# Expert 3's gate weights loaded in three pieces during routing, in rooms that are dead by then

## The chip, the core and the metric

The kernel runs on one core of a Trainium2 chip. The metric is the device time of one execution in microseconds, as the median of several runs. The core's engines are TensorE (PE, with its weight loads as PEld), VectorE (DVE), ScalarE (ACT), GpSimd (POOL) and SyncE (SP). SP computes nothing in this kernel; it issues loads, in the order of its program, and waits on semaphores in between.

## What is computed

One step of a one-layer decoder for 512 prompt tokens and 64 sample tokens: a mixer with sparse attention and pooling, then a mixture of experts, then a final norm. The change concerns the experts:

```python
xt = xn.reshape(-1, 1024)                       # 576 tokens
g_sel = argmax(xt @ w_router_group + b)         # one of 4 groups
top_v, top_i = top_k(expert logits in group, 2) # 2 of its 8 experts
for each of the 32 experts e, for its tokens x:
    hb = silu(x @ w_exp_gate[e]) * (x @ w_exp_up[e])   # 1024 -> 512
    y  = (hb @ w_exp_down[e]) * weight                 # 512 -> 1024
h = h + sum of the two rows y of each token
y_out = rms_norm(h, final_norm_g)
```

Each expert has three matrices of 2048 KB in float32 (gate, up, down), 96 blocks of weights in all, and each is read once.

## The kernel before

**Memory.** One tensor, `arena`, holds everything on chip; tiles are names for columns of it, and rooms are used again when what they held is dead. The weights of the experts have three sets of rooms: set 0 (`wg[0]`, `wu[0]`, `wd[0]`), set 1 and set 2 (`wg2`, `wu2[0]`, `wu2[1]`, `wd[2]`). Expert c uses set c mod 3. Sets 0 and 1 have gate and up side by side, so that one product of 512 columns covers half of both (line 1063); in set 2 they lie apart, and two products of 256 columns stand in its place (lines 1060 and 1061).

**Order of SP.** While the output projection and routing run, SP issues gate 0, up 0, down 0, gate 2, the two halves of `w_out`, and gate 1. After the output projection (`h_done`) it issues up 1 and down 1 (lines 538 and 521); after the normalised tokens are stored (`s_xst`, lines 540 and 541) up 2 in two halves (542, 543); after the rows of expert 1 have been gathered (`xg_in`) down 2; then the final norm's gain `fgrow` (547). Expert 3 uses the rooms of expert 0. Its gate and up are loaded in halves (line 555): the first when PE is through with the first half of expert 0's products (`first_half`), the second when it is through with all of them (`gu_done`). Down 3 follows when expert 0's down products are done (`y_done`). From expert 4 on `load_six` does the same with whole matrices: gate and up of expert c wait for the gate and up products of expert c - 3, down of expert c for its down products. Gate 4 (line 517) so waits for expert 1.

**PE.** After the logits (`route`, whose last `r_done` makes five) PE waits for the ranks of the tokens, multiplies the one-hot rows with them for the list of each expert's tokens, and goes on to the experts. For each: turn the gathered rows (line 1047), gate and up products, turn of the next expert's rows, turn of h (1073), down products (1080). PE begins the next expert's gate and up as soon as its weights have come (`s_gu`, `part_in`).

**The others.** VectorE works out routing in tiles `t32` (six of 160 columns); its line 1686 makes `onehot`, and its `flag_ready` comes when the largest number of tokens of an expert is known, the last use of `t32`. GpSimd stores the normalised tokens (`xn2`, line 1925), gathers the rows of each expert (line 1801) and scatters its results to `y_d` (line 1805); at the end it gathers the two rows of each token from `y_d` (lines 1966 and 1798), VectorE adds them, and `final` multiplies with `fgrow`.

Of the kernel before, what the change touches and what calls it, by code (L numbers as in the profile page):

```python
# [13 lines left out]
P = 128  # L14
D = 1024
KD = D // P
# [9 lines left out]
TILES = 5  # L26
# [8 lines left out]
NE = EG * EPG  # L35
DE = D // 2
KE = DE // P
CAP = 64
# [89 lines left out]
def program(nc, consts, where, x_prompt, x_sample, cache_k, cache_v, cache_idx_k, state_pool, page_table,  # L128
# [24 lines left out]
    with ctx:  # L153
        AW = 53200
# [8 lines left out]
        def at(off, *dims, rows=P):  # L163
            n = int(np.prod(dims))
            assert off + n <= AW, (off, dims)
            v = arena[0:rows, off:off + n]
            if len(dims) == 2:
                return v.rearrange("p (a b) -> p a b", b=dims[1])
            if len(dims) == 3:
                return v.rearrange("p (a b c) -> p a b c", b=dims[1], c=dims[2])  # L170
            return v
# [5 lines left out]
        def bank(b, n=512, rows=slice(0, P), at0=0):  # L177
            return psum[rows, b * 512 + at0:b * 512 + at0 + n]
# [3 lines left out]
        XNT = 4160  # L182
# [19 lines left out]
        ss3, rt3, rstd3 = stats[:, 50:55], stats[:, 55:60], stats[:, 20:25]  # L202
# [3 lines left out]
        o = SMALL  # L206
# [23 lines left out]
        o = ZA + P * 9  # L230
# [6 lines left out]
        o = ZA  # L237
# [3 lines left out]
        o = PR  # L241
# [3 lines left out]
        o = PR  # L245
# [8 lines left out]
        o = ZB  # L254
# [32 lines left out]
        o = SMALL  # L287
        SG = o
        sgB = [at(o + k * NT, NT) for k in range(KD)]
        assert SG + KD * NT <= GAR  # L290
        o = GAR + 4 * NT
# [2 lines left out]
        g2row, wr = at(W2D + D, D), at(W2D + 2 * D, KD, P); o += 4 * D  # L294
        assert W2D + 2 * D >= ZB and KD * P == D
        resid = at(o, TILES, D); o += TILES * D
        fgrow = at(where["newcausal"][0], D)
        assert where["newcausal"][0] >= BANDS + 4 * DE and where["newcausal"][0] + D <= where["tri"][0]
        RT = o
        t32 = [at(o + j * 160, TILES, NE) for j in range(6)]; o += 960  # L300
        gmax, least, top1, top2, vdf, vex, gw, s1, s2, w1, w2, w_lo, w_hi, r1, r2, w_early, w_late = (at(o + j * TILES, TILES) for j in range(17)); o += 17 * TILES
        ghot, gsh, gex = (at(o + j * TILES * EG, TILES, EG) for j in range(3)); o += 3 * TILES * EG
        ab = at(o, 80).bitcast(BF16).rearrange("p (t e) -> p t e", e=NE); o += 80
# [2 lines left out]
        lastb = at(o, NE // 2).bitcast(BF16); o += NE // 2  # L306
        pmax = at(o, TILES); o += TILES
        flag = arena[:, o:o + 1].bitcast(I32); o += 1
        assert o <= AW - 512, o
        o = SG + 128 + 5 * D  # L310
        rbias = at(o, EG + NE); o += EG + NE
        lg = at(o, TILES, EG + NE); o += TILES * (EG + NE)
# [4 lines left out]
        wg2 = at(XNT, KD, DE)  # L317
        o = SG + 128
# [4 lines left out]
        wu2 = [at(BANDS, 4, DE), at(GAR, 4, DE)]  # L323
        o = SG
        trib = at(o, 64).bitcast(BF16); o += 64
        oneb = at(o, 64).bitcast(BF16); o += 64
        xg = [at(o + s * D, 512) for s in range(2)]; o += 2 * D
        xT = [at(o + s * 512, KD // 2, P) for s in range(2)]; o += 1024
        sg = [at(o + s * 512, DE // 2) for s in range(2)]; o += 1024
        hb = [at(o + s * 512, DE // 2) for s in range(2)]; o += 1024  # L330
        hT = [at(o + s * 256, KE // 2, P) for s in range(2)]; o += 512
        yo = [at(W1 - D + s * 512, 512) for s in range(2)]
        onehot = at(SG + 128 + 4 * D, TILES, 2, CAP)
        assert TILES * 2 * CAP <= D and 2 * CAP == P
        sidx2 = arena[:, o:o + 2].bitcast(I32); o += 2
        sidx = [sidx2[:, s:s + 1] for s in range(2)]
# [5 lines left out]
        wg = [at(b, KD, DE) for b in (W0, W1)]  # L342
        wu = [at(b + 4096, KD, DE) for b in (W0, W1)]
# [27 lines left out]
            sl_done smx_done sex_done srec_done spv_done son_done sot_done sot_ev knew_ev att_all  # L371
            g_done raw_ev gs_done gate_ev br_ev m_done h_done h_add sq2 rt2 rs2 xs2_r x2t x2e xn2_r r_done r_add
            gexp_in gexp_out tri_ready a_ready rank_done flag_ready zero_st zero_w dest_ready sc_st
            y_comb sq3 rt3 rs3 fin_ready y_out part_in sidx_set oh_ready tok_done tok_out sidx_in dvc plc passed first_half""").split()}
        s_x = [sem(f"x_in{i}") for i in range(TILES)]
        s_y = [sem(f"y_rows_in{i}") for i in range(TILES)]
        s_res = sem("resid_in")
# [5 lines left out]
        s_xst = [sem(f"xn2_stored{s}") for s in range(2)]  # L383
        M = [{n: sem(f"{n}{s}") for n in
              ("xg_in xt_done xt_ev gu_done silu h_ready "
               "ht_done ht_ev y_done y_ev y_st").split()} for s in range(2)]

        s_gu = [sem(f"gate_up_in{j}") for j in range(3)]
# [50 lines left out]
        def _(sp):  # L439
# [61 lines left out]
            u_v = w_exp_up[0].rearrange("e (p k) n -> e p (k n)", k=KD)  # L501
            d_v = w_exp_down[0].rearrange("e (q p t) n -> e p q (t n)", q=2, t=KE // 2)

            def flat(t):
                return t.rearrange("p k n -> p (k n)")
# [14 lines left out]
            def load_down(e, j):  # L520
                sp.dma_start(by_half(wd[j]), d_v[bass.ds(e, 1), :, :].squeeze(0)).then_inc(s_wd[j], 16)
# [15 lines left out]
            sp.wait_ge(S["h_done"], TILES)  # L537
            sp.dma_start(flat(wu[1]), u_v[1]).then_inc(s_gu[1], 16)
            load_down(1, 1)
            sp.wait_ge(s_xst[0], 48)  # L540
            sp.wait_ge(s_xst[1], 32)
            sp.dma_start(flat(wu2[0]), u_v[2, :, 0:4 * DE]).then_inc(s_gu[2], 16)
# [1 line left out]
            sp.wait_ge(M[1]["xg_in"], 16)  # L544
            load_down(2, 2)
            sp.wait_ge(S["late_in"], 80)
            sp.dma_start(fgrow, final_norm_g.unsqueeze(0).to_broadcast([P, D])).then_inc(S["late_in"], 16)
            for half in range(2):
                if half:
                    sp.wait_ge(M[0]["gu_done"], 1)  # L550
                else:
                    sp.wait_ge(S["first_half"], 1)
                ks = slice(4 * half, 4 * half + 4)
                for w, v in ((wg[0], g_v), (wu[0], u_v)):
                    sp.dma_start(flat(w[:, ks, :]), v[3, :, 4 * half * DE:4 * (half + 1) * DE]).then_inc(s_gu[0] if half else S["part_in"], 16)
            sp.wait_ge(M[0]["y_done"], 1)
            load_down(3, 0)
            load_six(0, skip=4)
# [3 lines left out]
            for s in range(2):  # L562
                m = M[1 - s]
                n = (NE - 5 + s) // 2 + 1
                sp.wait_ge(m["gu_done"], n)
                if s:
                    sp.wait_ge(S["part_in"], 64)
                for half in range(2):
                    ks = slice(4 * half, 4 * half + 4)
                    for w, v in ((wg[s], g_v), (wu[s], u_v)):  # L570
                        sp.dma_start(flat(w[:, ks, :]), v[NE - 2 + s, :, 4 * half * DE:4 * (half + 1) * DE]).then_inc(s_gu[s] if half else S["part_in"], 16)
                sp.wait_ge(m["y_done"], n)
                load_down(NE - 2 + s, s)

            sp.wait_ge(S["flag_ready"], 1)
            over = sp.value_load(flag[0:1, 0:1], min_val=0, max_val=NT)
# [17 lines left out]
        def _(pe):  # L594
# [452 lines left out]
                    last = pe.transpose(bank(0, P, at0=t * P), xg[s][:, t:KD // 2 * (P - 1) + t + 1:KD // 2], ident)  # L1047
                last.then_inc(m["xt_done"], 1)

            def gate_up(m, s, n, j=0, halves=None, first=False):  # L1050

                pe.wait_ge(m["xt_ev"], n + 1)
                for k in range(KD):
                    if halves and k == 4:
                        pe.wait_ge(s_gu[j], halves)
                    x_k = xT[s][:, k % 4, CAP * (k // 4):CAP * (k // 4) + CAP]
                    for q in range(2):
                        rows, cut = slice(CAP * q, CAP * q + CAP), slice(256 * q, 256 * q + 256)
                        if j == 2:
                            pe.matmul(bank(2 + s, 256, rows), x_k, wg2[:, k, cut], start=(k == 0), stop=(k == KD - 1), skip_group_check=True)  # L1060
                            last = pe.matmul(bank(2 + s, 256, rows, 256), x_k, wu2[k // 4][:, k % 4, cut], start=False, stop=(k == KD - 1), skip_group_check=True)  # L1061
                        else:
                            last = pe.matmul(bank(2 + s, 512, rows).rearrange("p (w n) -> p w n", w=2), x_k,  # L1063
                                             wgu[j][:, :, DE * k + 256 * q:DE * k + 256 * q + 256], start=(k == 0), stop=(k == KD - 1))
                    if first and k == 3:
                        last.then_inc(S["first_half"], 1)
                last.then_inc(m["gu_done"], 1)
# [17 lines left out]
            def expert(i, c, last=False, first=False):  # L1085
                s, j = c % 2, c % 3
                m, n, use = M[s], 3 * i + c // 2, 2 * i + c // 3 + 1
                if last:
                    pe.wait_ge(S["part_in"], 64 + 32 * s)
                    gate_up(m, s, n, j, GU_STEP[j] * use)  # L1090
                else:
                    if first and c == 3:
                        pe.wait_ge(S["part_in"], 32)
                    pe.wait_ge(s_gu[j], GU_STEP[j] * use)
                    gate_up(m, s, n, j, first=first and c == 0)
                if not (last and s):
                    turn_x(M[1 - s], 1 - s, n + s)
                turn_h(m, s, n)
                pe.wait_ge(s_wd[j], 16 * use)
                down(m, s, n, j)  # L1100
# [306 lines left out]
        def _(dve):  # L1407
            chain = [0]

            def link(ins):  # L1410

                chain[0] += 1
                ins.then_inc(S["dvc"], 1)
                dve.wait_ge(S["dvc"], chain[0])
# [267 lines left out]
            link(dve.tensor_tensor(t32[2], rank, t32[4], ALU.mult))  # L1682
            dve.tensor_reduce(r1, t32[1], AX, ALU.add)
            link(dve.tensor_reduce(r2, t32[2], AX, ALU.add))
            for k, r in enumerate((r1, r2)):
                ins = dve.tensor_tensor(onehot[:, :, k, :], iota[:, 0:CAP].unsqueeze(1).to_broadcast([P, TILES, CAP]),
                                        r.unsqueeze(2).to_broadcast([P, TILES, CAP]), ALU.is_equal)
# [361 lines left out]
```

## Time and profile before

| | us |
|---|---|
| median of 3 runs | 1079.64 (1079.25 to 1081.33) |
| span of the profiled execution | 1078.2 |
| PE busy | 948.8 (88%) |
| DVE busy | 338.8 (31%) |
| ACT busy | 201.7 (19%) |
| POOL busy | 196.8 (18%) |

The profile is one execution of the program. Its times are microseconds from the first instruction. "Busy" is the time in which an engine had at least one instruction running; products on PE are pipelined, so a busy PE is not one at its peak. DMA transfers run on 16 engines, which serve a hardware queue (SP's loads) and a software queue (GpSimd's gathers, scatters and stores). The chain that ended last follows each wait back to what released it.

### The profile page before, as it was taken

The numbers are of one execution on the slowest core, as the hardware profiler recorded it, in microseconds if no ns is written. First come the engines' busy times: TensorE is split into PE (matmuls) and PEld (weight loads), VectorE is DVE, ScalarE is ACT, GpSimd is POOL, SyncE is SP. The second block draws the span as 40 slices with busy tenths as digits, with TensorE's granted clock in tenths as the row PEclk, the third lists the DMA queues.
The fourth block names the chain that finished last, engine by engine and source line by source line (L and its number), as shares of the span: only waits on it lengthen the run. The fifth ranks groups of instructions, "written<-read, shape, count | busy, mean of one in ns | idle before, by whom it ended". The sixth has DMA issues, their size and how long they took to land.

```text
span 1078.2 us, 12247 instructions
## 1 busy us (share of the span) xinstructions
PE 948.8 (88%) x4745; PEld 534.2 (50%) x4745; DVE 338.8 (31%) x756; ACT 201.7 (19%) x446; POOL 196.8 (18%) x296
## 2 busy tenths in 40 slices
PE   7989999999999999999998999888888877877870
PEld 6644444777676566774553544424334243432420
DVE  3269999965441111330135000000000000000016
ACT  3143110223343334001121000000000000000012
POOL 2740650100001200000231112201111111111122
PEclk9999999999999999999999999999899999999995
DMA  9920211430203832934038999999999999999986
GB/s 341 395 97 1 78 57 68 153 149 18 79 1 138 265 145 69 359 153 156 40 131 322 423 424 422 423 419 426 423 422 424 422 426 421 425 425 423 418 341 208
DMA packets 53690, 283.82 MB, mean 263 GB/s; under 512 B 8684, under 2 KB 9552, under 8 KB 33031
## 3 DMA queue, kind: packets, MB, share of 16 engines
q1 hardware_dynamic: 42807, 246.24, 57.0%
q0 software_dynamic: 10784, 36.97, 9.4%
q8 instruction: 29, 0.48, 0.2%
q14 instruction: 14, 0.11, 0.0%
q10 hardware_dynamic: 56, 0.01, 0.0%
HBM read 267.41 MB, written 23.17 MB: 270 GB/s over the span
## 4 chain that ended last, share of the span: by engine, by line
PE 55%; DMA 26%; DVE 3%; ACT 2%; issue 2%; SPq 1%; POOL 0%; POOLq 0%; ACTq 0%; DVEq 0%
DMA arena<-in_w_exp_up 24%; PE psum L788 11%; PE psum L957 6%; PE psum L626 5%; PE psum L975 5%; PE psum L1063 4%; PE psum L1060 4%; PE psum L1061 4%; PE psum L1080 3%; PE psum L909 1%; DMA y_d<-arena 1%; PE psum L875 1%; PE psum L837 1%; PE psum L859 1%; PE psum L999 1%
## 5 line engine op out<-in xcount | busy, mean ns | idle before, releaser
L1063 PE MATMUL psum<-arena 128*64 128x512 f32 x704 | 164.1, 619 | 28.9 <-DMA arena<-in_w_exp_up 28.2
L1080 PE MATMUL psum<-arena 128*64 128x512 f32 x512 | 116.9, 597 | 17.7 <-ACT arena L1365 17.7
L788 PE MATMUL psum<-arena 128*128 128x288 f32 x480 | 124.6, 412 | 0.0
L1063 PEld LDWEIGHTS psum<-arena 128*64 128x64 f32 x704 | 54.8, 143 | 136.2 <-issue 101.6
L788 PEld LDWEIGHTS psum<-arena 128*128 128x128 f32 x480 | 88.4, 190 | 30.3 <-issue 8.1
L1734 DVE TENSOR_TENSOR arena<-arena,psum 128x256 f32<-128x256 f32 x32 | 13.5, 421 | 274.7 <-ACT arena L1361 274.7
L1361 ACT ACTIVATE arena<-psum 128x256 f32<-128x256 f32 x32 | 12.3, 383 | 402.8 <-PE psum L1063 270.5
L626 PE MATMUL psum<-arena 128*128 128x512 f32 x192 | 84.5, 594 | 0.2 <-ACT arena L1232 0.2
L1080 PEld LDWEIGHTS psum<-arena 128*64 128x64 f32 x512 | 40.4, 136 | 72.1 <-issue 71.4
L1060 PE MATMUL psum<-arena 128*64 128x256 f32 x320 | 56.8, 413 | 15.3 <-DMA arena<-in_w_exp_up 15.3
L1742 DVE COPY arena<-psum 128x512 f32<-128x512 f32 x31 | 21.4, 692 | 152.2 <-PE psum L1080 152.2
L1945 POOL CAST arena<-arena 128x1 int32 x30 | 5.5, 183 | 316.8 <-DVE arena L1742 316.8
L957 PE MATMUL psum<-arena 128*128 128x288 f32 x256 | 62.2, 406 | 0.0
L626 PEld LDWEIGHTS psum<-arena 128*128 128x128 f32 x192 | 35.7, 190 | 42.8 <-issue 41.7
L975 PE MATMUL psum<-arena 128*128 128x512 f32 x128 | 55.8, 593 | 1.1 <-issue 1.1
L1139 ACT COPY arena<-psum 128x512 f32<-128x512 f32 (+6 forms) x106 | 46.8, 490 | 50.4 <-PE psum L848 29.3
L1061 PE MATMUL psum<-arena 128*64 128x256 f32 x320 | 55.7, 405 | 0.0
L957 PEld LDWEIGHTS psum<-arena 128*128 128x128 f32 x256 | 48.6, 190 | 13.4
L1060 PEld LDWEIGHTS psum<-arena 128*64 128x64 f32 x320 | 27.3, 145 | 32.4 <-DMA arena<-in_w_exp_up 21.4
L1805 POOL DMA_INDIRECT y_d<-arena x32 | 34.2, 1069 | 38.6 <-POOL arena L1945 27.4
L1496 DVE MAX8 arena<-arena 64x8 f32<-64x1032 f32 x32 | 39.3, 1227 | 1.0
L1801 POOL DMA_INDIRECT arena<-xn_d,arena x32 | 33.3, 1042 | 30.5 <-POOL arena L1939 25.9
(291 smaller groups left out, 1090.0 us busy)
## 6 DMA issues: line engine op xcount, KB each, us to landing
arena<-in_w_exp_down SPq DMA_DIRECT2D x32, 2048.0 KB, 36.9
arena<-in_w_exp_gate SPq DMA_DIRECT2D x29, 2048.0 KB, 32.3
arena<-in_w_exp_up SPq DMA_DIRECT2D x19, 2048.0 KB, 37.2
arena<-in_w_exp_up SPq DMA_DIRECT2D x26, 1024.0 KB, 33.4
arena<-in_w_in SPq DMA_DIRECT2D x7, 2048.0 KB, 8.8
y_d<-arena SPq DMA_DIRECT2D x1, 8192.0 KB
arena<-in_w_exp_gate SPq DMA_DIRECT2D x6, 1024.0 KB, 13.9
arena<-in_x_prompt SPq DMA_DIRECT2D x8, 512.0 KB, 8.2
```

Source lines behind the costliest of these rows:

```text
L626: last = pe.matmul(bank(b, n, slice(0, r)), lhs, w[:, k, 0:n], start=(k == 0), stop=(k == KD - 1))
L788: last = pe.matmul(bank(2 + n % 2 if n < SAMPLE_G else 2, HN), ring[slot % 2][:, k, m * P:(m + 1) * P], xnT[:, k, HN * hh:HN * hh + HN], s ...
L957: last = pe.matmul(bank(b, HN), w[:, 4 * br + k, m * P:(m + 1) * P], src[:, k, tc], start=(k == 0), stop=(k == 3))
L975: last = pe.matmul(bank(4 + 2 * (i % 2) + half), sgA[k][:, i * P:(i + 1) * P], ring[(R_OUT + half) % 2][:, k, :], start=(k == 0), stop=(k ...
L1060: pe.matmul(bank(2 + s, 256, rows), x_k, wg2[:, k, cut], start=(k == 0), stop=(k == KD - 1), skip_group_check=True)
L1061: last = pe.matmul(bank(2 + s, 256, rows, 256), x_k, wu2[k // 4][:, k % 4, cut], start=False, stop=(k == KD - 1), skip_group_check=True)
L1063: last = pe.matmul(bank(2 + s, 512, rows).rearrange("p (w n) -> p w n", w=2), x_k, wgu[j][:, :, DE * k + 256 * q:DE * k + 256 * q + 256], ...
L1080: last = pe.matmul(bank(4 + s, 512, slice(64 * half, 64 * half + 64)), hT[s][:, k % 2, CAP * (k // 2):CAP * (k // 2) + CAP], wd[j][:, k, 5 ...
L1139: last = act.copy(out, src(b))
L1496: link(dve.max(s8, from_))
L1801: pool.indirect_dma_start(xg[s], None, xn2_d, bass.IndirectOffsetOnAxis(ap=sidx[s], axis=0), bounds_check=2 * NT - 1, oob_is_err=False).th ...
L1805: pool.indirect_dma_start(y_halves, bass.IndirectOffsetOnAxis(ap=syid[s], axis=0), yo[s], None, bounds_check=2 * FIRST - 1, oob_is_err=Fal ...
```

## The change

The gate of expert 3 no longer goes to `wg[0]`, where it has to wait for expert 0, but to three pieces `wg3`, in rooms of their own: 4 of its 8 row blocks (1024 KB) behind the tiles `xT` of the expert phase, where the normalised tokens' transposes were; 2 (512 KB) in a dead stretch of constants, where `fgrow` lay; 2 (512 KB) at the end of the arena, where `t32` now lies.

- SP issues the second piece behind down 1 without a wait, the first when all logits are done (`r_done`), both ahead of up 2, and the third behind down 2, after waits for the zero fill of `y_d` (`fill_out`) and for the flag.
- `fgrow` moves to the room of `wg2`, and its load from behind down 2 to the end, behind down 31.
- Only up 3 is still loaded in halves behind `first_half` and `gu_done`.
- On PE expert 3 runs in the form of set 2, two products of 256 columns in place of one of 512, and waits for the pieces (`part_in`, `extra_in`, `s_gu`).
- The tiles `xg`, `xT`, `sg` and `hb` move closer together, `onehot` shares its room with `sg` and `hb`, and VectorE waits for a store of the normalised tokens (`s_xst[1]`) ahead of it.

```diff
-        fgrow = at(where["newcausal"][0], D)
+        fgrow = at(XNT, D)
-        t32 = [at(o + j * 160, TILES, NE) for j in range(6)]; o += 960
+        LATE_ROOM = AW - 1024
+        t32 = [at(LATE_ROOM + j * 160, TILES, NE) for j in range(6)]
...
-        xg = [at(o + s * D, 512) for s in range(2)]; o += 2 * D
-        xT = [at(o + s * 512, KD // 2, P) for s in range(2)]; o += 1024
-        sg = [at(o + s * 512, DE // 2) for s in range(2)]; o += 1024
-        hb = [at(o + s * 512, DE // 2) for s in range(2)]; o += 1024
+        xg = [at(o + s * 512, 512) for s in range(2)]; o += D
+        xT = [at(o + s * 512, KD // 2, P) for s in range(2)]; o += D
+        onehot = at(o, TILES, 2, CAP)
+        sg = [at(o + s * 256, DE // 2) for s in range(2)]; o += 512
+        hb = [at(o + s * 256, DE // 2) for s in range(2)]; o += 512
+        wg3 = [at(o, 4, DE), at(where["newcausal"][0], 2, DE), at(LATE_ROOM, 2, DE)]; o += 2 * D
...
             load_down(1, 1)
+            sp.dma_start(flat(wg3[1]), g_v[3, :, 4 * DE:6 * DE]).then_inc(S["extra_in"], 16)
+            sp.wait_ge(S["r_done"], TILES)
+            sp.dma_start(flat(wg3[0]), g_v[3, :, 0:4 * DE]).then_inc(S["part_in"], 16)
             sp.wait_ge(s_xst[0], 48)
             sp.wait_ge(s_xst[1], 32)
...
             sp.wait_ge(S["late_in"], 80)
-            sp.dma_start(fgrow, final_norm_g.unsqueeze(0).to_broadcast([P, D])).then_inc(S["late_in"], 16)
+            sp.wait_ge(S["fill_out"], 32)
+            sp.wait_ge(S["flag_ready"], 1)
+            sp.dma_start(flat(wg3[2]), g_v[3, :, 6 * DE:]).then_inc(s_gu[0], 16)
             for half in range(2):
...
-                for w, v in ((wg[0], g_v), (wu[0], u_v)):
-                    sp.dma_start(flat(w[:, ks, :]), v[3, :, 4 * half * DE:4 * (half + 1) * DE]).then_inc(s_gu[0] if half else S["part_in"], 16)
+                sp.dma_start(flat(wu[0][:, ks, :]), u_v[3, :, 4 * half * DE:4 * (half + 1) * DE]).then_inc(s_gu[0] if half else S["part_in"], 16)
...
                 load_down(NE - 2 + s, s)
+            sp.wait_ge(M[1]["gu_done"], NE // 2 - 1)
+            sp.dma_start(fgrow, final_norm_g.unsqueeze(0).to_broadcast([P, D])).then_inc(S["late_in"], 16)
...
-                        if j == 2:
-                            pe.matmul(bank(2 + s, 256, rows), x_k, wg2[:, k, cut], start=(k == 0), stop=(k == KD - 1), skip_group_check=True)
-                            last = pe.matmul(bank(2 + s, 256, rows, 256), x_k, wu2[k // 4][:, k % 4, cut], start=False, stop=(k == KD - 1), skip_group_check=True)
+                        if j == 2 or third:
+                            if third:
+                                gate = wg3[0][:, k, cut] if k < 4 else wg3[k // 2 - 1][:, k % 2, cut]
+                                up = wu[0][:, k, cut]
+                            else:
+                                gate, up = wg2[:, k, cut], wu2[k // 4][:, k % 4, cut]
+                            pe.matmul(bank(2 + s, 256, rows), x_k, gate, start=(k == 0), stop=(k == KD - 1), skip_group_check=True)
+                            last = pe.matmul(bank(2 + s, 256, rows, 256), x_k, up, start=False, stop=(k == KD - 1), skip_group_check=True)
...
-                    if first and c == 3:
+                    third = first and c == 3
+                    if third:
                         pe.wait_ge(S["part_in"], 32)
+                        pe.wait_ge(S["extra_in"], 16)
                     pe.wait_ge(s_gu[j], GU_STEP[j] * use)
-                    gate_up(m, s, n, j, first=first and c == 0)
+                    gate_up(m, s, n, j, first=first and c == 0, third=third)
...
             link(dve.tensor_reduce(r2, t32[2], AX, ALU.add))
+            dve.wait_ge(s_xst[1], 32)
             for k, r in enumerate((r1, r2)):
```

## Rows read from the trace of the kernel before

**Rows 1.** The page: GB/s moved by the DMA engines in 40 slices of 27 us.
```profile
GB/s 341 395 97 1 78 57 68 153 149 18 79 1 138 265 145 69 359 153 156 40 131 322 423 424 422 423 419 426 423 422 424 422 426 421 425 425 423 418 341 208
```

**Rows 2.** Expert loop as one window: busy per engine (count), clock, DMA share, GB/s.
```profile
690.00:1040.00 350.00, 285.92 (x1448) 128.26 (x1450) 25.27 (x46) 30.39 (x68) 54.24 (x89) 0.95 1.01 423
```

**Rows 3.** The chain that ended last, pieces: start, us, what.
```profile
691.73 36.68 DMA arena<-in_w_exp_up
...
972.07 36.56 DMA arena<-in_w_exp_up
```

**Rows 4.** SP's issues in order of time: start, us of the issue, line, transfer.
```profile
571.07 0.33 SPq L542 DMA_DIRECT2D arena<-in_w_exp_up  x1
...
580.63 0.38 SPq L521 DMA_DIRECT2D arena<-in_w_exp_down  x1
581.05 0.47 SPq L547 DMA_DIRECT2D arena<-in_final_norm_g  x1
585.02 0.33 SPq L555 DMA_DIRECT2D arena<-in_w_exp_gate  x1
...
588.84 0.56 SPq L555 DMA_DIRECT2D arena<-in_w_exp_up  x1
594.23 0.38 SPq L521 DMA_DIRECT2D arena<-in_w_exp_down  x1
601.10 0.33 SPq L517 DMA_DIRECT2D arena<-in_w_exp_gate  x1
```

**Rows 5.** Windows around the start of the experts, columns as in rows 2.
```profile
570.00:572.00 2.00, 2.00 (x28) 1.15 (x26) 1.66 (x7) 0.00 (x0) 0.90 (x2) 1.00 0.40 166
...
578.00:580.00 2.00, 0.80 (x3) 0.18 (x2) 1.69 (x13) 0.00 (x0) 0.78 (x1) 1.00 0.44 129
580.00:582.00 2.00, 1.23 (x8) 0.78 (x10) 1.66 (x11) 1.38 (x2) 0.35 (x2) 1.00 0.41 61
...
582.00:606.00 24.00, 22.14 (x104) 9.28 (x102) 1.81 (x5) 3.17 (x7) 3.33 (x5) 1.00 0.98 407
```

**Rows 6.** Issue to landing: gathers of 576.35 and 581.84, down 2, gate 4.
```profile
arena<-xn_d,arena POOLq DMA_INDIRECT x1, 3.4
...
arena<-xn_d,arena POOLq DMA_INDIRECT x1, 7.6
...
arena<-in_w_exp_down SPq DMA_DIRECT2D x1, 2048.0 KB, 9.2
...
arena<-in_w_exp_gate SPq DMA_DIRECT2D x1, 2048.0 KB, 10.8
```

**Rows 7.** The first gather on POOL and the first product of expert 0 on PE.
```profile
576.35 1.11 POOL L1801 DMA_INDIRECT arena<-xn_d,arena  x1 [4.26 <-DVE arena L1707]
...
581.34 7.09 PE L1063 MATMUL psum<-arena 128*64 128x512 f32 x32 [0.77 <-ACT arena L1357]
```

**Rows 8.** POOL's first memset behind the stores of xn2; the one-hot on DVE.
```profile
571.11 0.52 POOL L1929 MEMSET arena<- 128x512 f32 x1 [6.47 <-DMA xn_d<-arena]
...
571.85 0.89 DVE L1686 TENSOR_TENSOR arena<-arena 128x320 f32<-128x320 f32 x2
```

**Rows 9.** Gate and up products on PE: experts 1 and 3, then two later ones.
```profile
594.00 7.07 PE L1063 MATMUL psum<-arena 128*64 128x512 f32 x32
...
619.20 1.06 PE L1063 MATMUL psum<-arena 128*64 128x512 f32 x4
...
697.16 7.09 PE L1063 MATMUL psum<-arena 128*64 128x512 f32 x32 [2.23 <-DMA arena<-in_w_exp_up]
712.61 8.78 PE L1063 MATMUL psum<-arena 128*64 128x512 f32 x32 [2.65 <-DMA arena<-in_w_exp_up]
```

**Rows 10.** The tail: a window, the first gather of y, the last scatter.
```profile
1044.00:1046.00 2.00, 1.23 (x6) 0.72 (x8) 0.07 (x1) 0.37 (x1) 1.49 (x2) 1.00 0.30 59
...
1043.41 1.06 POOL L1966 DMA_INDIRECT arena<-y_d,arena  x1 [6.47 <-DMA y_d<-arena]
...
1050.36 2.04 POOL L1805 DMA_INDIRECT y_d<-arena  x1 [0.36 <-issue]
```

More of the change, by code:

```diff
@@ L308, in program @@
         flag = arena[:, o:o + 1].bitcast(I32); o += 1
-        assert o <= AW - 512, o
+        LATE_ROOM = AW - 1024
+        assert o <= LATE_ROOM, o
+        t32 = [at(LATE_ROOM + j * 160, TILES, NE) for j in range(6)]
         o = SG + 128 + 5 * D
@@ L326, in program @@
         oneb = at(o, 64).bitcast(BF16); o += 64
-        xg = [at(o + s * D, 512) for s in range(2)]; o += 2 * D
-        xT = [at(o + s * 512, KD // 2, P) for s in range(2)]; o += 1024
-        sg = [at(o + s * 512, DE // 2) for s in range(2)]; o += 1024
-        hb = [at(o + s * 512, DE // 2) for s in range(2)]; o += 1024
+        xg = [at(o + s * 512, 512) for s in range(2)]; o += D
[3 more added lines that the diff above has]
+        hb = [at(o + s * 256, DE // 2) for s in range(2)]; o += 512
+        assert o == SG + 128 + 3 * D
+        wg3 = [at(o, 4, DE), at(where["newcausal"][0], 2, DE), at(LATE_ROOM, 2, DE)]; o += 2 * D
         hT = [at(o + s * 256, KE // 2, P) for s in range(2)]; o += 512
         yo = [at(W1 - D + s * 512, 512) for s in range(2)]
-        onehot = at(SG + 128 + 4 * D, TILES, 2, CAP)
         assert TILES * 2 * CAP <= D and 2 * CAP == P
@@ L373, in program @@
             gexp_in gexp_out tri_ready a_ready rank_done flag_ready zero_st zero_w dest_ready sc_st
-            y_comb sq3 rt3 rs3 fin_ready y_out part_in sidx_set oh_ready tok_done tok_out sidx_in dvc plc passed first_half""").split()}
+            y_comb sq3 rt3 rs3 fin_ready y_out part_in sidx_set oh_ready tok_done tok_out sidx_in dvc plc passed first_half extra_in""").split()}
         s_x = [sem(f"x_in{i}") for i in range(TILES)]
@@ L1048, in turn_x, with gate_up @@
                 last.then_inc(m["xt_done"], 1)
-            def gate_up(m, s, n, j=0, halves=None, first=False):
+            def gate_up(m, s, n, j=0, halves=None, first=False, third=False):
                 pe.wait_ge(m["xt_ev"], n + 1)
```

## The prediction

> **What bounds the kernel now.** I read the page's slices first [rows 1]: from the middle of the span on, the DMA engines move some 420 GB/s in slice after slice, while the slices before that, routing and what leads to it, hold far less. One long window over the expert loop [rows 2] gives 423 GB/s at a DMA share of 1.01, with PE at 286 of 350 us. The chain of waits [rows 3] agrees: from 691.73 on its long pieces are landings of `w_exp_up`, 36 us each, down to the one issued at 972.07. So the stream of expert weights sets the end: whatever makes that stream start earlier, or takes bytes out of it, should move the end by as much. One block of 2048 KB is 2.10 MB and costs 2.10 / 423 = 4.96 us; a piece of 512 KB costs 1.24 us.
>
> The next question is where the stream begins to be without gaps. The list of SP's issues [rows 4] has the order, the 2 us windows [rows 5] the holes. There is a hole at 570 to 572 (share 0.40) and a second one from 578 to 582 (0.44 and 0.41), since up 2 is issued at 571.07 and down 2 only at 580.63, when expert 1's rows have been gathered. Behind them the share is 0.98 up to 606 [rows 5] and 1.01 in the expert loop. What is issued there is paced by PE: both halves of expert 3's gate and up follow expert 0's products (585.02, 588.84), down 3 follows expert 0's down products (594.23), gate 4 follows expert 1's gate and up products (601.10). PE takes 12.6 us per expert here (expert 1 starts at 594.00, expert 3 at 619.20, 25.2 us for two) [rows 9], three blocks take the queue 3 x 4.96 = 14.9 us, so from gate 4 on a backlog grows and the stream is bound by bytes alone.
>
> **What the change moves.** Expert 3's gate (2.10 MB) leaves the place after 585. 1.57 MB of it go behind down 1, into the hole before up 2; 0.52 MB take the place of the final gain's load, which has the same size and goes behind down 31. So the stretch between 583 and gate 4 carries 2.10 MB less, 4.96 us of DMA time.
>
> **How much of that reaches the end.** Only what makes gate 4 arrive earlier counts, and its issue at 601.10 is PE's doing. Now it lands 10.8 us after its issue [rows 6], at 611.9. Down 2, issued into an idle queue, landed 9.2 us after its issue [rows 6]. That gives two bounds for the queue after the change. If gate 4 finds an idle queue, it lands at 601.10 + 9.2 = 610.3: gain 1.6 us. If the end of down 3 covers its start, down 3 decides: its own queue is empty by then, since up 3 alone is ahead of it and 2.10 MB less, so it lands at 594.23 + 9.2 = 603.4, plus some 0.6 us for the gather and the scatter beside it (0.26 MB each at 423 GB/s, half of which I give to it), and gate 4 lands 4.96 us behind that, at 609.0: gain 2.9 us. I take 2.3, the middle, because down 3 is about to end when gate 4 is issued. The other 2 to 3 us of the 4.96 become idle time of the queue before 602: PE has to free the rooms. From gate 4 on every later landing moves by the same amount, as the bytes behind it are unchanged and the backlog grows.
>
> **What it costs ahead of expert 0.** PE's first expert waits for the gather issued at 576.35, which lands 3.4 us later [rows 6, 7]; its data move after up 2's, in the hole. With 1.57 MB (3.7 us) more in the queue and some 1.8 us of hole at 571 filled by them, up 2's data end about 1.9 us later than now, at 579.5 instead of 577.6, and the gather's start falls into busy engines. Lower bound: the two queues share the engines, the gather loses its own 0.26 MB once, 0.6 us. Upper bound of the likely case: it starts when up 2 is through, 1.9 us. The worst row is the gather issued at 581.84 under a full queue, 7.6 us to landing [rows 6], 4.2 us more. I take 1.3 us, between the first two, since the queue ahead of it is finite. All of it is paid in full: expert 0, expert 1 and with them the issue of gate 4 move by it. The gather of expert 1 moves likewise, and with it SP's wait ahead of down 2; that load and the last piece of the gate then stand in front of up 3, but with 2.10 MB less behind them they are done before down 3 is issued.
>
> On this point the Trainium skill speaks (DMA: Bandwidth & Descriptors, "Queues, rings and completion order"): each DMA engine goes round-robin between the queues that have work, a packet at a time, so a gather does not stand behind the weights. By that rule the delay is the lower bound, 0.6 us. This case's row of 7.6 us against 3.4 us speaks for more: 0.26 MB that only took turns would lose 0.6 us, not 4.2. The delay of 1.3 us stands on the rows alone.
>
> **The small terms.** The wait for the store of xn2 ahead of the one-hot on VectorE: GpSimd's memset at 571.11, which waits for both stores, had them landed, and the one-hot starts at 571.85 [rows 8], so at least 0.7 us of cover. Both stores travelled under a full queue already, so I take nothing; if they came 2 us later, ranks, tokens and the gather behind them on VectorE and GpSimd would lose some 1.3 us. The waits that SP gets are past when it reaches them: the last logits' wait lies under up 1 and down 1 in the queue, the wait for the flag ends some 0.1 us before or after expert 1's rows have come, and what stands behind it, up 3, waits for 585 anyway. Expert 3 in separate gate and up products: expert 2 already runs in that form, and PE's pace of 12.6 us, the mean of one expert in each form, is also that from expert 0 (581.34) to expert 1 (594.00) [rows 7, 9]; nothing, and what it would cost lies in the stretch where PE later waits for weights. The new waits of expert 3 on PE are for loads that land before 592, 27 us ahead. Other strides and other rooms of tiles: nothing.
>
> The final gain at the end: SP has issued everything by 1021, so 0.52 MB follow down 31. Between bounds: 1.24 us if it pushes the gathers of y (first at 1043.41, scatter behind them at 1050.36) by its whole length, nothing if it fits between: the engines stand nearly idle from 1044 to 1046 (share 0.30) [rows 10] until the gathers' data come. I take 0.2 us, near the lower end, because that hole is nearly as long as the load. It can't gain there; what it gave in the old place is in the 4.96 us above.
>
> **Sum.** 2.3 - 1.3 - 0.2 = 0.8 us earlier. The profiled span is 1078.2 us, the median 1079.64 us, so 1.4 us lie outside the span and I leave them. Span 1077.4, time **1078.8 us**. A measurement of this kernel can tell about 0.2% (2.16 us) from no change; 0.8 is below that. The bounds of this case alone: 2.9 - 0.6 - 0 = 2.3 faster, 1.6 - 1.9 - 1.2 = 1.5 slower, so 1077.3 to 1081.1.
>
> **Rivals.** First, *the gather is not in the way*: it takes turns with up 2 (0.6 us) and down 3 covers gate 4's start, 2.9 - 0.6 = 2.3 us, 1077.3. For it speaks the finite queue, against it the 7.6 us row. The rule of the skill named above makes the delay of this rival.
>
> Second, *all bytes count*: rooms do not hold gate 4 back, the whole 4.96 us come out of the stream: 1074.7. For it: the windows from 582 on have no hole now [rows 5]. Against: 601.10 is SP's wait on PE, and 10.8 against 9.2 us leaves only 1.6 us of queue in front of gate 4.
>
> Third, *slower*: expert 0's gather meets the full queue. Its place is 576 to 583; its price is up to 4.2 us, by the row of 7.6 us; it decides from a delay of 2.3 us on, where the gain at gate 4 is eaten, and above it the whole stream to the end starts later than now: 4.2 - 2.3 + 0.2 = 2.1 us slower, 1081.7. PE's clock can add to it by the same wait: after an idle time of 2.65 us PE ran the same 32 products in 8.78 us instead of 7.09, after 2.23 us it did not [rows 9]; the idle time ahead of expert 0's rows would be that long even with the delay that I forecast (its first product waits 0.77 us behind the transposes now [rows 7], which wait for the gather). The lower level (1.2 instead of 2.4 GHz) would add 8.78 - 7.09 = 1.7 us: 1083.4, or 1080.5 on top of the forecast.
>
> Fourth, *it does not do what it says*: the pieces reach the queue too late for the hole (wait for the last logits longer than down 1's data). The bytes then stand ahead of up 2 all the same; about 1079.6.
>
> **Chances.** Forecast 0.55; first rival 0.20; second 0.07; third 0.15; fourth 0.03. Faster by over 0.2%: first and second, 0.27. Slower: third, 0.15. Within: 0.58. The range leaves out the second rival and the upper half of the third: from 1076.4 (the first rival, and 0.9 us of what I left idle ahead of gate 4 used as well) to 1082.0.
>
> **What would show it.** In the profile of the changed kernel: the window 570 to 572 full, the gather at 576.35 landing 4 to 5.3 us after its issue instead of 3.4, expert 0's first product at 582 to 583.3; a hole in the DMA windows near 595 to 597 and another, short, before gate 4; gate 4 landing 9 to 9.5 us after an issue at 602.4; the wait for the last `w_exp_up` of the chain ending about 1 us earlier than at 1008.6. Wrong would be: no hole before gate 4 (then the second rival), a gather of 6 us and more (the third), or a first gather of y whose data come over 1 us later behind the last load.

## The result, and the profile after

| | median, us | ratio to before (95% interval) |
|---|---|---|
| before | 1080.37 | 1 |
| the change | 1083.05 (1081.09 to 1084.72, 10 runs) | 1.0025 (1.0017 to 1.0034) |

The change makes the kernel 2.7 us slower. The forecast was 0.8 us faster, with a range up to 1082.0, so it missed the time, the sign and the range. Its profiled span is 1081.8 us against 1078.2.

The long window over the expert loop is what it was, 423 GB/s at a share of 1.01 [rows 2], so the stream of weights still sets the pace. Columns as there:

```profile
690.00:1040.00 350.00, 287.13 (x1478) 130.06 (x1476) 25.57 (x46) 30.84 (x69) 54.56 (x89) 0.96 1.01 423
```

The difference lies ahead of it. The windows around the start of the experts after the change, to be held against [rows 5]:

```profile
570.00:572.00 2.00, 1.57 (x27) 1.10 (x28) 1.63 (x7) 0.02 (x1) 0.28 (x1) 1.00 0.99 412
578.00:580.00 2.00, 1.20 (x3) 0.19 (x1) 1.71 (x12) 0.00 (x0) 1.02 (x2) 1.00 1.00 418
580.00:582.00 2.00, 0.00 (x0) 0.00 (x0) 1.66 (x11) 0.00 (x0) 0.00 (x0) 1.00 0.45 166
582.00:592.00 10.00, 8.94 (x36) 3.71 (x36) 0.73 (x5) 1.87 (x2) 1.20 (x2) 0.83 0.82 305
592.00:598.00 6.00, 5.04 (x26) 2.30 (x24) 0.42 (x1) 1.34 (x3) 0.00 (x0) 1.00 0.86 283
598.00:602.00 4.00, 4.00 (x20) 1.55 (x18) 0.69 (x1) 0.00 (x0) 1.44 (x3) 1.00 0.69 225
```

The hole at 570 is filled (0.40 before, 0.99 after), and the queue is now full at 578 to 580, where it was at 0.44. Behind it new holes have come: 0.86 and 0.69 between 592 and 602, where there was none. SP's issues after the change, for [rows 4]:

```profile
571.69 0.33 SPq L548 DMA_DIRECT2D arena<-in_w_exp_up  x1
...
582.47 0.38 SPq L524 DMA_DIRECT2D arena<-in_w_exp_down  x1
...
589.16 3.76 SPq L562 DMA_DIRECT2D arena<-in_w_exp_up  x2
598.37 0.38 SPq L524 DMA_DIRECT2D arena<-in_w_exp_down  x1
605.24 0.33 SPq L520 DMA_DIRECT2D arena<-in_w_exp_gate  x1
```

Up 2 is issued 0.6 us later than before, which is the offset of this whole execution (up 1 at 557.52 instead of 556.96). But the first load that waits for expert 0's products comes 4.1 us later (up 3 at 589.16, line 562; before it was gate 3 at 585.02), down 3 4.1 (598.37), and gate 4 4.1 (605.24 instead of 601.10). So PE is 3.6 us late at expert 0, beyond the offset. Two rows of PE and one of the gather (issue to landing) say where:

```profile
582.29 0.72 PE L1056 MATMUL psum<-arena 128*128 128x128 f32 x4 [3.09 <-DMA arena<-xn_d,arena]
583.78 8.79 PE L1077 MATMUL psum<-arena 128*64 128x512 f32 x32 [0.77 <-ACT arena L1373]
```

```profile
arena<-xn_d,arena POOLq DMA_INDIRECT x1, 5.3
```

The gather of expert 0 lands 5.3 us after its issue instead of 3.4 [rows 6], PE idles 3.09 us for it, and the 32 products of expert 0 then take 8.79 us instead of 7.09 [rows 7], at a granted clock of 0.83 in the mean of 582 to 592. 1.9 and 1.7 us make the 3.6.

The packets of the two queues show where the gather's 1.9 us go. Each row has the queue, its packets, MB and share of the 16 engines; `q0` is GpSimd's queue, `q1` SP's. Before the change from 578.00 to 578.50, some 1.7 us after the gather's issue:

```profile
q0 software_dynamic: 20, 0.08, 64.7%
```

after it from 578.50 to 579.00, 1.6 us after the issue and later, and then from 580.00 to 580.50:

```profile
q1 hardware_dynamic: 28, 0.22, 105.0%
...
q0 software_dynamic: 55, 0.12, 63.7%
q1 hardware_dynamic: 14, 0.06, 28.3%
```

Before, the first packets of GpSimd's queue run about 1.7 us after the gather's issue, when SP's queue is nearly empty. After the change SP's packets have the engines alone until 2.9 us after the issue, and then both queues move together.

What the shorter queue gives back is seen at gate 4: it lands 8.3 us after its issue instead of 10.8 [rows 6].

```profile
arena<-in_w_exp_gate SPq DMA_DIRECT2D x1, 2048.0 KB, 8.3
```

So gate 4's landing moves by 3.6 - 2.5 = 1.1 us, beyond the offset, to the later side. That does not make the 3.6 us between the two spans yet, nor the 2.7 between the medians. More shows at the end, in PE's first products of experts 28 and 29 (after the change):

```profile
995.41 7.09 PE L1077 MATMUL psum<-arena 128*64 128x512 f32 x32 [1.24 <-DMA arena<-in_w_exp_up]
1010.93 1.13 PE L1074 MATMUL psum<-arena 128*64 128x256 f32 x4 [2.71 <-DMA arena<-in_w_exp_up]
```

and in the same rows before:

```profile
993.17 8.75 PE L1063 MATMUL psum<-arena 128*64 128x512 f32 x32 [2.90 <-DMA arena<-in_w_exp_up]
1008.68 0.66 PE L1060 MATMUL psum<-arena 128*64 128x256 f32 x4 [1.05 <-DMA arena<-in_w_exp_up]
```

In the expert loop PE's waits alternate: an expert that waits some 2.7 us mostly runs at the lower level of the clock, takes some 1.6 us longer, and the next one waits some 1.1 us. Inside the stream no cost of it shows, as the next wait is shorter by as much. But expert 30 follows expert 29 without a wait, and the gathers of y at the end wait for the scatter of expert 30's rows; so PE's time at expert 29 is on that way. Before the change expert 28 was the slow one, after it expert 29: its first four products take 1.13 us instead of 0.66, and the scatter of expert 30's rows starts 28.6 us after up 29 has landed instead of 27.1. In the chain that ended last, after the change:

```profile
972.54 38.34 DMA arena<-in_w_exp_up
...
1039.52 6.54 DMA y_d<-arena
```

and before, behind the landing of up 29 [rows 3]:

```profile
1035.75 6.68 DMA y_d<-arena
```

Expert 31 does wait once more, for up 31 (0.40 us after the change, 0.42 and 1.32 before), beside this chain. In the second trace of the change, and in those with 7 fillers and with the filler at expert 29, the chain runs through up 31's landing instead.

### The profile page after: what moved, and what is told of

Same layout as the page of the kernel before. It is cut to its first block, busy times and chain, and to the rows that moved or that the text cites. A ratio compares the mean times of both kernels' runs of the same rounds, so it can differ in the third digit from the quotient of the medians.

```text
span 1081.8 us, 12315 instructions
## 1 busy us (share of the span) xinstructions
PE 949.3 (88%) x4777; PEld 537.1 (50%) x4777; DVE 338.7 (31%) x756; ACT 201.8 (19%) x446; POOL 197.4 (18%) x296
## 3 DMA queue, kind: packets, MB, share of 16 engines
q1 hardware_dynamic: 42951, 246.24, 56.9%
## 4 chain that ended last, share of the span: by engine, by line
PE 55%; DMA 26%; DVE 3%; ACT 2%; issue 2%; SPq 1%; POOL 0%; POOLq 0%; ACTq 0%; DVEq 0%
DMA arena<-in_w_exp_up 24%; PE psum L797 11%; PE psum L966 6%; PE psum L635 5%; PE psum L984 5%; PE psum L1077 4%; PE psum L1074 4%; PE psum L1075 4%; PE psum L1094 3%; PE psum L918 1%; PE psum L884 1%; PE psum L846 1%; PE psum L868 1%; DMA y_d<-arena 1%; PE psum L1008 1%
## 5 line engine op out<-in xcount | busy, mean ns | idle before, releaser
L1077 PE MATMUL psum<-arena 128*64 128x512 f32 x672 | 160.5, 632 | 29.5 <-DMA arena<-in_w_exp_up 28.7
L1094 PE MATMUL psum<-arena 128*64 128x512 f32 x512 | 116.9, 597 | 17.7 <-ACT arena L1381 17.7
L1077 PEld LDWEIGHTS psum<-arena 128*64 128x64 f32 x672 | 52.8, 145 | 135.3 <-issue 102.3
L1074 PE MATMUL psum<-arena 128*64 128x256 f32 x352 | 60.3, 399 | 13.9 <-DMA arena<-in_w_exp_up 13.9
L1075 PE MATMUL psum<-arena 128*64 128x256 f32 x352 | 59.6, 394 | 0.0
```

Source lines behind the costliest of these rows:

```text
L1074: pe.matmul(bank(2 + s, 256, rows), x_k, gate, start=(k == 0), stop=(k == KD - 1), skip_group_check=True)
L1075: last = pe.matmul(bank(2 + s, 256, rows, 256), x_k, up, start=False, stop=(k == KD - 1), skip_group_check=True)
L1094: last = pe.matmul(bank(4 + s, 512, slice(64 * half, 64 * half + 64)), hT[s][:, k % 2, CAP * (k // 2):CAP * (k // 2) + CAP], wd[j][:, k, 5 ...
```

## The experiments

Theory A: the pieces ahead of up 2 delay the gather of expert 0, the longer wait lets PE's clock fall, both push gate 4, and the stream ends as much later as gate 4 lands later. Theory B: the start does not matter, the end does. Theory C, formed later: part of the loss is the clock at expert 29. The table gathers what the traces show; times of gate 4 are from the issue of up 1 in the same trace, so that the offset of an execution is out. "Ahead" is what of gate 3 is issued before up 2. A filler is a product on PE whose result is not used; the kernel already runs five ahead of expert 0 (`keep_busy`). Each kernel was measured beside the kernel before, whose medians there were 1080.37 to 1080.59 us. A trace is of one execution and need not be like the median run: those with 7 fillers, with the final gain last and with the filler at expert 29 are of runs of 1083.62, 1082.34 and 1083.98 us, 1.7 to 2.0 us above the medians.

| kernel | ahead, MB | gather, us | PE's wait for it, us | first 32 products, us | gate 4 issued | gate 4 landed | median, us |
|---|---|---|---|---|---|---|---|
| before | 0 | 3.4 | 1.20 | 7.09 | 44.1 | 54.9 | 1080.37 |
| before, second trace | 0 | 3.4 | 1.20 | 7.09 | 44.2 | 55.2 | 1080.67 |
| the change | 1.57 | 5.3 | 3.09 | 8.79 | 47.7 | 56.0 | 1083.05 |
| the change, second trace | 1.57 | 6.0 | 3.83 | 8.54 | 48.2 | 56.6 | 1082.62 |
| change, 7 fillers | 1.57 | 5.9 | 2.03 | 8.59 | 48.2 | 56.9 | 1081.75 |
| change, 9 fillers | 1.57 | 5.6 | none | 7.09 | 46.4 | 54.9 | 1080.26 |
| change, 1024 KB ahead | 1.05 | 4.0 | 1.84 | 8.78 | 46.5 | 54.5 | 1080.65 |
| change, 512 KB ahead | 0.52 | 3.5 | 1.32 | 7.09 | 44.2 | 53.3 | 1079.19 |
| change, none ahead | 0 | 3.4 | 1.26 | 7.09 | 44.2 | 53.7 | 1079.22 |
| before, final gain last | 0 | 3.1 | 0.98 | 8.79 | 45.6 | 55.3 | 1080.33 |
| change, filler at expert 29 | 1.57 | 5.2 | 3.07 | 8.78 | 47.7 | 56.2 | 1082.29 |
| 512 KB ahead, fillers at both | 0.52 | 3.3 | 0.32 | 7.09 | 44.1 | 52.8 | 1078.71 |

**The pieces behind the gathers.**

```diff
-            sp.dma_start(flat(wg3[1]), g_v[3, :, 4 * DE:6 * DE]).then_inc(S["extra_in"], 16)
-            sp.wait_ge(S["r_done"], TILES)
-            sp.dma_start(flat(wg3[0]), g_v[3, :, 0:4 * DE]).then_inc(S["part_in"], 16)
...
             load_down(2, 2)
+            sp.dma_start(flat(wg3[1]), g_v[3, :, 4 * DE:6 * DE]).then_inc(S["extra_in"], 16)
+            sp.wait_ge(S["r_done"], TILES)
+            sp.dma_start(flat(wg3[0]), g_v[3, :, 0:4 * DE]).then_inc(S["part_in"], 16)
```

> The changed kernel with all three pieces of gate 3 behind down 2, so behind the gathers of experts 0 and 1; the final gain stays at the end. Theory A: the gather of expert 0 lands 3.4 us after its issue again, the first products take 7.1 us, gate 4 is issued at about 601; the queue ahead of it is shorter than before by the final gain alone, 0.52 MB, so gate 4 lands up to 1.24 us earlier than before the change: 1079.2 (1080.4 - 1.2). Theory B: near 1083, since the end is that of the changed kernel.

Measured: 1079.22 us, ratio to before 0.9990 (0.9981 to 0.9999), so 3.8 us less than the change. The gather takes 3.4 us, gate 4 is issued where it was before and lands 1.1 us earlier (9.6 us after its issue instead of 10.8):

```profile
601.05 0.33 SPq L520 DMA_DIRECT2D arena<-in_w_exp_gate  x1
```

```profile
arena<-in_w_exp_gate SPq DMA_DIRECT2D x1, 2048.0 KB, 9.6
```

All the rest of the change is in this kernel, the rooms, the waits, the form of expert 3's products, the final gain at the end. The place of 1.57 MB in the queue is the cause of the loss, as A says. Theory B falls: the end is that of the change, expert 29 at the lower clock included. Gate 4's 1.1 us fit the 1.24 us of the final gain's 0.52 MB, which the queue ahead of it no longer carries.

**The final gain alone.**

```diff
-        fgrow = at(where["newcausal"][0], D)
+        fgrow = at(XNT, D)
...
-            sp.wait_ge(S["late_in"], 80)
-            sp.dma_start(fgrow, final_norm_g.unsqueeze(0).to_broadcast([P, D])).then_inc(S["late_in"], 16)
...
                 load_down(NE - 2 + s, s)
+            sp.wait_ge(M[1]["gu_done"], NE // 2 - 1)
+            sp.dma_start(fgrow, final_norm_g.unsqueeze(0).to_broadcast([P, D])).then_inc(S["late_in"], 16)
```

> The kernel before with one part of the change alone: the final gain in the room of set 2's gate, loaded behind down 31. Theory A: 0.52 MB less ahead of gate 4 and nothing at the end: gate 4 lands 1.2 us earlier, 1079.2. Theory B in its form that the final gain's load costs its length at the end: 1080.4, the 1.2 us given back there. If it cost more than its length: above 1081.

Measured: median 1080.33, from 1077.34 to 1082.34, ratio 0.9989 (0.9980 to 0.9998). The interval lies below 1 and holds A's 0.9989; that the load costs its full length at the end (ratio 1) is just outside it. But the median is that of the kernel before beside it (1080.37): four of the eleven runs lie at 1077.3 to 1077.9 us, the other seven from 1079.6 up, so a gain is not settled. In the trace, of the slowest run, gate 4 lands 9.7 us after its issue instead of 10.8, as A says. It also shows what may be one reason for the spread: here PE waited 0.98 us for the rows and ran the first products at the lower clock all the same.

```profile
579.22 0.72 PE L1047 MATMUL psum<-arena 128*128 128x128 f32 x4 [0.98 <-DMA arena<-xn_d,arena]
580.71 8.79 PE L1063 MATMUL psum<-arena 128*64 128x512 f32 x32 [0.77 <-ACT arena L1357]
```

**Two doses.** 512 KB ahead of up 2 and 1024 KB behind down 2 (first edit), and the other way round (second).

```diff
-            sp.wait_ge(S["r_done"], TILES)
-            sp.dma_start(flat(wg3[0]), g_v[3, :, 0:4 * DE]).then_inc(S["part_in"], 16)
...
             load_down(2, 2)
+            sp.wait_ge(S["r_done"], TILES)
+            sp.dma_start(flat(wg3[0]), g_v[3, :, 0:4 * DE]).then_inc(S["part_in"], 16)
```

> The changed kernel with only the 512 KB piece ahead of up 2 (it fits into the hole of 570.6 to 572), and the 1024 KB piece behind down 2 with the last one. Theory A: the gather of expert 0 lands within 0.3 us of before the change, no fall of the clock at the start; 1.05 MB less between the gathers and gate 4 than before the change: gate 4 lands 2.0 to 2.5 us earlier, 1078.1. Theory B: near 1083.

```diff
-            sp.dma_start(flat(wg3[1]), g_v[3, :, 4 * DE:6 * DE]).then_inc(S["extra_in"], 16)
...
             load_down(2, 2)
+            sp.dma_start(flat(wg3[1]), g_v[3, :, 4 * DE:6 * DE]).then_inc(S["extra_in"], 16)
```

> The changed kernel with the 1024 KB piece ahead of up 2 and the 512 KB piece behind down 2: a dose between the split (0.52 MB ahead, gather 3.5 us) and the change (1.57 MB ahead, gather 5.3 us). Theory A: the hole at 571 takes 0.6 to 0.8 MB, the rest delays up 2 and the gather by 0.6 to 1.0 us, so the gather takes 4.0 to 4.5 us; time between the two, 1080 to 1081.5. If the gather's delay did not depend on the bytes ahead: 3.4 or 5.3.

Measured: 1079.19 (0.9991, 0.9982 to 1.0000) and 1080.65 (1.0002, 0.9993 to 1.0011). The gather takes 3.1 to 3.4, 3.3 to 3.5, 4.0 and 5.2 to 6.0 us with 0, 0.52, 1.05 and 1.57 MB ahead: the first half MB is free, as the hole of 571 takes it, and what is beyond delays the gather. A's 4.0 to 4.5 us for the middle dose holds. The split misses A's 1078.1: gate 4 lands 1.6 us earlier than before, not 2.0 to 2.5, 9.1 us after its issue. It is no faster than the kernel with nothing ahead, so the 0.52 MB that were free to bring forward brought nothing that can be measured.

**Fillers ahead of expert 0.** In the change, more fillers while PE waits for the rows, 7 instead of 5 in one kernel (below) and 9 in another.

```diff
-            keep_busy(7, 5, resid[:, 0, 0:512])
+            keep_busy(7, 7, resid[:, 0, 0:512])
```

> The changed kernel with two more filling products on PE ahead of expert 0 (7 instead of 5; one is 0.91 us in the row of ten records in 4.56 us), so that PE idles about 1.2 us before expert 0's rows come, as before the change, and not 3.1 us. Theory A (the start: the gather of expert 0 comes 1.9 us later, PE's clock falls to 1.2 GHz behind the longer idle time, both push gate 4 and with it the stream): the first 32 products take 7.1 instead of 8.8 us, gate 4 is issued and lands 1.7 us earlier, time about 1081.4 (1083.05 - 1.7). Theory B (the end: the fall of the clock ahead of expert 29, or the final gain's load behind down 31): the first products get faster as well, but the time stays near 1083.

> The changed kernel with 9 filling products ahead of expert 0 instead of 5 (7 left an idle time of 2.0 us, since the gather took 5.9 us, and the clock fell all the same). They end at about 582.0, so PE idles under 0.5 us before the rows of expert 0. Theory A: the first 32 products take 7.1 us, gate 4 is issued 1.7 us earlier than in the change, time about 1081.4. If the clock's fall at expert 0 costs nothing at the end: 1083.

Measured: 1081.75 (1.0015, 1.0003 to 1.0027; single runs from 1079.52 to 1087.05) and 1080.26 (1.0003, 0.9994 to 1.0013). Seven are too few in the trace: PE still waited 2.03 us and the products took 8.59. That A's 1081.4 came out nearly all the same is not explained by it, as the traced run took 1083.62; what the faster runs did at expert 0 is not shown. With nine the wait is gone, and with it the fall, although the gather still takes 5.6 us:

```profile
581.54 0.72 PE L1056 MATMUL psum<-arena 128*128 128x128 f32 x4
583.03 7.09 PE L1077 MATMUL psum<-arena 128*64 128x512 f32 x32 [0.77 <-ACT arena L1373]
```

Gate 4 lands at 54.9 from up 1, as before the change, and the time is that of before. So with the clock held the delay of the gather and the shorter queue cancel (5.6 - 3.4 = 2.2 against 10.8 - 8.5 = 2.3 us). The medians fell by 2.8 us, more than the 1.7 of the products; the trace of this kernel also has expert 29 at the higher level, which the change's two traces have not. So the fall at expert 0 is shown in the trace by its 1.7 us; its share of the medians is not measured alone.

**A filler ahead of expert 29.** In the change, the last full group of six is written out behind the loop.

```diff
-            with pe.Fori(1, 5) as i:
+            with pe.Fori(1, 4) as i:
                 for c in range(6):
                     expert(i, c)
+            for c in range(6):
+                if c == 5:
+                    keep_busy(7, 2, resid[:, 0, 0:512])
+                expert(4, c)
```

> The changed kernel with two filling products (1.8 us) on PE ahead of expert 29, whose group of six is written out after a loop one turn shorter. In the profiled run of the change PE idled 2.71 us there and ran expert 29's gate and up in 8.71 us; before the change it idled 1.05 us and took 7.18. Theory A says nothing of this place: 1083. Theory C (part of the loss is the clock's level at expert 29, which lies on the path to the end): idle time under 1 us, the products at 7.2 us, time 0.8 to 1.5 us earlier, 1081.5 to 1082.3, and runs less spread. Against C would be: products at 7.2 us and time unchanged.

Measured: 1082.29 (1.0019, 1.0009 to 1.0029). PE's wait is down to 0.78 us and the products run at the higher level:

```profile
1010.43 0.66 PE L1074 MATMUL psum<-arena 128*64 128x256 f32 x4 [0.78 <-DMA arena<-in_w_exp_up]
```

But the interval overlaps that of the change, and in this trace the way from up 29 to the scatter is 28.1 us, not 27.1: PE, earlier now, waits 0.76 us for the second half of up 30, which lands at 1027.46. So C's mechanism is in the trace, its price of 0.8 us is not resolved, and part of it would be lost to the loads of expert 30 anyway.

**Second traces.**

> The changed kernel once more, unaltered, for a second trace. Theory A: the gather of expert 0 lands 5 to 6 us after its issue, PE idles over 2 us and runs the first 32 products in 8.6 to 8.8 us, gate 4 lands 56 us after the issue of up 1 (56.05 in the first trace). Theory C: the way from the landing of up 29 to the scatter of expert 30's rows is 28.5 us where expert 29's products take over 8.5 us (28.64 in the first trace), 27.1 where they take 7.2.

> The kernel before once more, for a second trace. Theory A: the gather of expert 0 lands 3.4 us after its issue, gate 4 lands 54.9 us after the issue of up 1 (as in the first trace) if the first 32 products take 7.1 us, and up to 1.7 us later if the clock falls at expert 0 here as well. Theory C: from the landing of up 29 to the scatter of expert 30's rows 27.1 us with expert 29's products at 7.2 us, 28.5 with the fall.

Measured: 1082.62 (1.0016, 1.0004 to 1.0027) and 1080.67 (1.0002, 0.9990 to 1.0013). Issue to landing of the first gather, then the first products of expert 29, in the second trace of the change:

```profile
arena<-xn_d,arena POOLq DMA_INDIRECT x1, 6.0
```

```profile
1010.77 1.13 PE L1074 MATMUL psum<-arena 128*64 128x256 f32 x4 [2.83 <-DMA arena<-in_w_exp_up]
```

and of before:

```profile
1009.21 0.66 PE L1060 MATMUL psum<-arena 128*64 128x256 f32 x4 [1.00 <-DMA arena<-in_w_exp_up]
```

Both terms are there again: the gather at 6.0 against 3.4 us, gate 4 1.4 us later from up 1 (56.6 against 55.2), and 28.6 against 27.1 us from up 29 to the scatter. That the lower clock meets expert 29 is not tied to the early pieces, though: the kernels with none and with 512 KB ahead have it too in their one trace (28.8 and 28.5 us), and their medians are below that of before. How many runs of a kernel have it is not known.

**Split and fillers together.** The first edit of the two doses (512 KB ahead), 6 fillers ahead of expert 0 instead of 5, and the edit above with two ahead of expert 29.

> The split (0.52 MB ahead of up 2, the rest behind down 2) with 6 filling products ahead of expert 0 instead of 5 and two ahead of expert 29: what A and C together would make of it. A alone: 1079.2, as the split. A and C: the split less 0.8 us, 1078.4, and a maximum below 1080.5.

Measured: 1078.71 us (1077.62 to 1080.12), 0.9985 (0.9976 to 0.9994), the lowest median here, 1.7 us under before and 4.3 under the change. Its interval overlaps that of the split alone, so what the fillers add is not resolved.

## Why the prediction was wrong

**What bounds the kernel: right.** The stream does, and from gate 4 to the last waits it moves as a whole: from gate 4's landing to that of up 29 it took 396.8 and 396.6 us in the traces before, 397.3 and 397.0 after.

**The gain at gate 4: right in size, in part by luck.** 2.3 us were taken; with the issue 3.6 us later and the landing 1.1 us later the shorter queue gave 2.5. Also right that PE would hold back part of the 4.96 us: about half was lost, and the holes of 592 to 602 are the idle time that the sum named. But the value was the middle between an idle queue and a down 3 that decides, with gate 4 landing 4.96 us behind it. In the trace down 3 lands at 606.17, gate 4 7.4 us behind it and 8.3 after its own issue: that is near the case of the idle queue, for which the sum had 1.6. Its floor of 9.2 us from issue to landing was too high; gate 4 took 8.0 to 8.7 where the hole was in front of it, and this difference happens to lift 1.6 to the middle.

**The gather's delay: too small.** The step put it at 1.3 us between 0.6 and 1.9; it was 1.9 and 2.6 in the change's two traces (5.3 and 6.0 less 3.4). Nor was it wholly behind up 2: up 2 landed 3.1 us later than before, counted from up 1, and the gather's packets moved beside its last ones. In all five traces with 1.57 MB ahead the first packets of GpSimd's queue ran 2.9 us after the issue, and 1.7 us after it in those with up to 1.05 MB. In the second trace of the change, where the gather took 0.7 us longer still, that queue moves its last few packets 5.3 to 5.9 us after the issue; why they come late no row here tells. The rule of the Trainium skill (DMA: Bandwidth & Descriptors, "Queues, rings and completion order") that the queues take turns by the packet would have meant 0.6 us, by the prediction's estimate; no trace with 1.57 MB ahead bears that estimate out (1.8 to 2.6 us in five of them). Whether the gather's packets were ready to take turns before 2.9 us is not shown.

**The clock at expert 0: the step that failed.** It stood among the rivals as an addition of 1.7 us, with the remark that the forecast's own delay made the wait long enough (then 1080.5), and yet the sum took it at nothing. With a wait of 1.84 us and more the first products were slow in five traces of five (the change twice, with 7 fillers, with 1024 KB ahead, and with the filler at expert 29), with 0.98 to 1.32 in one of five. The term belonged into the sum: 8.79 instead of 7.09 us, 1.7 us, on the way to gate 4. With nine fillers ahead of expert 0, which leave the gather's delay as it is, the loss is gone, though in that trace expert 29 ran at the higher level too.

**The small terms: right.** The one-hot came at 572.40 without a wait, 0.55 us later than before, the offset. The final gain landed 24.3 us after its issue, behind down 31, and the first gather of y took 4.6 us against 4.5: no gather was pushed. Whether moving it alone makes the kernel faster is not settled (ratio 0.9989, medians 1080.33 and 1080.37).

**The end: not foreseen.** The forecast let everything behind gate 4 move by one amount. The clock's alternation in the loop puts 1.5 us more or less on expert 29. In both traces of each kernel it was in favour of the kernel before. Why it falls so is open: the kernels without the early pieces show it also, and the filler that took it away gained too little to be told apart. It goes with gate 3 in pieces, wherever they are issued: six of seven traces with the pieces and no filler ahead of expert 29 have it (not the one with nine fillers), and none of three without the pieces.

**The sum in the forecast's terms**, for the first traces: 1.9 + 1.7 - 2.5 at gate 4, 0.5 on the way through the stream, 1.5 at expert 29, 0.2 less behind it; with 0.6 of offset 3.5, against 1081.8 - 1078.2 = 3.6. This adds up two executions; the 2.7 us between the medians are not divided by it. The rival that came nearest is the third, by its mechanism and place; its price came from the clock (1.7 us) about as much as from the gather's delay (1.9 us, far from the 4.2 of the 7.6 us row), and it deserved more than 0.15.

## What to carry to other kernels

An empty queue in front of a small transfer that an engine waits for is not idle time to be filled: what is put ahead has to fit into holes that end before it, and here 0.5 MB fitted, 1.05 MB cost the gather 0.6 us and 1.6 MB about 2. When a wait on PE gets longer, take the clock behind it into the sum, at the price of the same products at the lower level. And when bytes are taken out of a stream, see first who releases the next load: here PE's pace let only 2.5 of the 5 us reach gate 4.

## What the runs showed of the hardware

A gather of 0.26 MB on GpSimd's queue took 3.1 to 3.5 us from issue to landing with up to 0.52 MB more ahead on SP's queue, 4.0 with 1.05 MB and 5.2 to 6.0 with 1.57 MB; in the last case its queue's first packets ran 2.9 us after the issue instead of 1.7. PE's clock level behind a wait is not a matter of that wait's length alone: at expert 0 it fell after 0.98 us in one trace and not after 1.20 to 1.32 in four, and in the loop of the kernel before it did not fall after 2.57 us (946.20). Single runs of one kernel lie 2 to 5 us apart, and 7.5 with seven fillers. The level of the clock at two places, expert 0 and expert 29, worth 1.5 to 1.7 us each between traces, may be part of this; no two traces of one kernel here differ in it.
